# The output projection of a decoder step: each token tile's two column halves taken together instead of one half for all tiles first

## Chip, cores and metric

The kernel runs on one core of one Trainium2 chip. The metric is the device time of one execution in microseconds (us), lower is better. The inputs and all arithmetic are 32-bit floats.

## What is computed

One inference step of a one-layer decoder, for a prompt of 512 tokens and for 8 samples of 8 tokens each: 576 tokens with 1024 channels. Two mixing branches (a recurrent one and an attention) run side by side, their results are merged through sigmoid gates, projected, added to the residual and normalised, and a mixture of 64 experts follows. The part that the change touches is the third and fourth line of this cut:

```
merged = (jax.nn.sigmoid(P[..., OFF_GR:OFF_GF]) * (y_r.astype(x.dtype) @ p['w_br_r'])
          + jax.nn.sigmoid(P[..., OFF_GF:IN_COLS]) * (y_f @ p['w_br_f']))
x = x + g1[:, None] * (merged @ p['w_out'])
h2 = modulate(x, p['norm2_g'], sh2, sc2)
x = x + g2[:, None] * lax.map(lambda t: moe_ffn(t, p), h2)
y = rmsnorm(x, p['normf_g'])
```

`modulate` is an RMS norm over a token's 1024 channels, times a gain, plus a shift. So `h2` of a token needs all 1024 columns of its output product, and the routing of the experts needs `h2` of all tokens.

## The kernel before

The program is written by hand for each engine, with semaphores between them; nothing is moved by a scheduler. The 576 tokens lie in five tiles (`NTT` = 5), four of 128 rows and one of 64. What matters here is one stretch of the program, between the merging of the branches and the experts.

**TensorE** (the block with `project_out`, `turn_h2`, `router`). After the last gated product (L2319) it waits until all of `mergedT` is written (`mg_out`). Then it takes ten output products. Product q multiplies one token tile by one half of `w_out` (512 columns), in eight matmuls of 128x512 at L2330, into PSUM bank q % 3. Before the change the tile is q % 5 and the half is q // 5: all five tiles with columns 0 to 511, and then all five with columns 512 to 1023. A product q of 3 or more waits for `x1_done` to reach q - 2, which says that the product three earlier has been read out of its bank. Between the products of the second half TensorE also turns `h2` of a tile for use as a stationary operand (`turn_h2`, L2339) and takes the router's product of a tile (`router`, L2347). After those come the shared expert (L2371, L2378, L2385) and the routing tables.

**VectorE** (`added_out`). For each product it multiplies by the gate `bc2[0]` (L1557) and adds to the residual `x1` (L1558, which counts `x1_done`). When a tile has both halves, it works out `h2` of the tile in four instructions, L1566, L1568, L1569 and L1570 (which counts `h_ready`), with a sum of squares (L1042) and a square root (L1046) by **ScalarE** between them. ScalarE also copies the turned `h2` out of PSUM (L1037, `turned_h2`), in program order after the next tile's sum of squares.

**SyncE's DMA queue**. All loads of this stretch are issued by SyncE one behind the other, and a wait in front of one holds back all that follow. The weights go in numbered blocks into a ring of three slots (`wring`). Block 24 is the first half of `w_out`, in slot 0; block 25 is the second half, in slot 1; block 26 is the shared expert's gate and up weights, in slot 2; block 27 is its down weights, in slot 1 once block 25 is used. `landed(n)` makes TensorE wait for block n, and `block_used(n)` says what SyncE waits for before it overwrites one. The order of the issues around the change is this:

```
            weights(23)
            weights(24)
            sp.wait_ge(mg_out, DC)
            sp.wait_ge(mod_stored, 16 * 8)
            load(gain2, t['norm2_g'].rearrange("(a n) -> a n", a=1).broadcast_to([128, D]), bc_landed)
            for k, j in enumerate((2, 3, 4)):
                load(bc2[:, k, 0, :], modD[0:1, j * D:j * D + D].broadcast_to([128, D]), bc_landed)
                for b in range(NB):
                    load(bc2[8 * b:8 * b + 8, k, 1, :],
                         modD[b + 1:b + 2, j * D:j * D + D].broadcast_to([8, D]), bc_landed)
            weights(25)
            weights(26)
```

`gain2` and `bc2` lie where `w_brr`, an operand of the gated products, lay before, so their loads wait for `mg_out`. After block 26 follow nine more loads out of `modD` and one of `normf_g`, then block 27, then five stores of `h2` to memory and the load of `e_bias`.

Of the kernel before, what the change touches and what calls it, by code (L numbers as in the profile page):

```python
# [29 lines left out]
NTT = NTP + 1  # L30
# [34 lines left out]
def tile_rows(i):  # L65
    return 128 if i < NTP else NSM


def build(nc, t, o):

    ctx = ExitStack()
    with ctx:
# [22 lines left out]
        def sem(name):  # L95
            return ctx.enter_context(nc.semaphore(name))
# [184 lines left out]
        def block_used(n):  # L281

            if n < 4:
                return ada_ps, n + 1
            if n < 10:
                return pj_ps, sum((b - a) // 128 for a, b in in_cols[:n - 3])
            if n < 12:
                return v_ps, NTT + n - 10
            if n < 20:
                return ada_ps, n - 7  # L290
            if n < 24:
                return mg_ps, 16 * ((n - 20) // 2) + 15 + (n - 20) % 2
            if n < 26:
                return xo_ps, NTT * (n - 23)
            return sg_ps, NTT

        w_landed = [sem(f"w_landed{k}") for k in range(3)]
# [40 lines left out]
        xo_ps, x1_done = sem("xo_ps"), sem("x1_done")  # L338
# [11 lines left out]
        def yk_of(q, half):  # L350

            n = q % 3 + (half if q == NTT - 1 else 0)
            return n, k_landed[n], 64 * (10 if n == 2 else 11) + 16 * (q // 3 + 1)
# [32 lines left out]
        def _(sp):  # L386
# [11 lines left out]
            def weights(n):  # L398

                kind, j = blocks[n]  # L400
                slot, landed = wring[slot_of[n]], w_landed[slot_of[n]]
                if n >= 3:
                    s, v = block_used(max(m for m in range(n) if slot_of[m] == slot_of[n]))
                    sp.wait_ge(s, v)
                if kind == "ada":
                    src = t['w_ada'].rearrange("(p c) n -> p c n", c=DC)[:, :, 512 * j:512 * j + 512]
                elif kind == "in":
                    a, b = in_cols[j]
                    slot = slot[:, :, 0:b - a]
                    src = t['w_in'].rearrange("(p c) n -> p c n", c=DC)[:, :, a:b]  # L410
                elif kind == "gate":
                    src = t['w_in'].rearrange("(p c) n -> p c n", c=DC)[:, :, j:j + 512]
                elif kind == "out":
                    src = t['w_out'].rearrange("(c p) n -> p c n", p=128)[:, :, 512 * j:512 * j + 512]
                elif kind == "shared":
                    slot = slot.rearrange("p c n -> p (c n)")
                    load(slot[:, 0:2048].rearrange("p (c n) -> p c n", c=DC), t['w_sh_gate'].rearrange("(p c) n -> p c n", c=DC), landed)
                    slot, src = slot[:, 2048:4096].rearrange("p (c n) -> p c n", c=DC), t['w_sh_up'].rearrange("(p c) n -> p c n", c=DC)
                elif kind == "down":
                    slot, src = wdown, t['w_sh_down'].rearrange("(p c) n -> p c n", c=2)  # L420
                load(slot, src, landed)
# [343 lines left out]
        def _(act):  # L765
            n = [0]
# [9 lines left out]
            def done(ins, s):  # L776

                signalled[s.name] = signalled.get(s.name, 0) + 1
                ins.then_inc(s, 1)
                act.wait_ge(s, signalled[s.name])  # L780
# [251 lines left out]
            def turned_h2(i):  # L1032
                T = tile_rows(i)
                for half in range(2):
                    act.wait_ge(tr1, 12 + 2 * i + half + 1)
                    src = psum[:, 4 + 2 * (i % 2) + half, 0:4 * T].rearrange("p (c s) -> p c s", c=4)
                    act.activation(hT[:, 4 * half:4 * half + 4, 128 * i:128 * i + T], src, ACT.Copy).then_inc(ev1, 1)  # L1037

            for i in range(NTT):
                r = tile_rows(i)  # L1040
                act.wait_ge(x1_done, NTT + i + 1)
                done(act.activation(h2[0:r, i, :], x1[0:r, i, :], ACT.Square, accum_out=ss[0:r, i:i + 1]), sq1)  # L1042
                if i >= 1:
                    turned_h2(i - 1)
                act.wait_ge(ms1, 1 + i + 1)
                act.activation(rstd[0:r, i:i + 1], rstd[0:r, i:i + 1], ACT.Sqrt).then_inc(sqrt1, 1)  # L1046
# [109 lines left out]
        def _(dve):  # L1156
            n = [0]

            def then(ins):

                n[0] += 1
                ins.then_inc(order_dve, 1)
                dve.wait_ge(order_dve, n[0])
# [3 lines left out]
            def done(ins, s):  # L1167

                signalled[s.name] = signalled.get(s.name, 0) + 1
                ins.then_inc(s, 1)  # L1170
                dve.wait_ge(s, signalled[s.name])
# [378 lines left out]
            for kind, r in ((0, 128), (1, NSM)):  # L1550
                then(dve.scalar_tensor_tensor(bc2[0:r, 2, kind, :], bc2[0:r, 2, kind, :], 1.0, gain2[0:r], ALU.add, ALU.mult))
            def added_out(q):
                i, half = q % NTT, q // NTT
                r, kind = tile_rows(i), i // NTP
                dve.wait_ge(xo_ps, q + 1)
                c = slice(512 * half, 512 * half + 512)
                then(dve.tensor_tensor(xo_tmp[0:r], psum[0:r, q % 3, :], bc2[0:r, 0, kind, c], ALU.mult))  # L1557
                done(dve.tensor_tensor(x1[0:r, i, c], x1[0:r, i, c], xo_tmp[0:r], ALU.add), x1_done)  # L1558

            for q in range(NTT):  # L1560
                added_out(q)
            for i in range(NTT):
                added_out(NTT + i)
                r, kind = tile_rows(i), i // NTP
                dve.wait_ge(sq1, 5 + i + 1)
                dve.tensor_scalar(rstd[0:r, i:i + 1], ss[0:r, i:i + 1], 1.0 / D, EPS, ALU.mult, ALU.add).then_inc(ms1, 1)  # L1566
                dve.wait_ge(sqrt1, 1 + i + 1)
                then(dve.reciprocal(rstd[0:r, i:i + 1], rstd[0:r, i:i + 1]))  # L1568
                then(dve.scalar_tensor_tensor(h2p[0:r], x1[0:r, i, :], rstd[0:r, i:i + 1], bc2[0:r, 2, kind, :], ALU.mult, ALU.mult))  # L1569
                done(dve.tensor_tensor(h2[0:r, i, :].rearrange("t (s p c) -> t p s c", s=2, c=4),  # L1570
                                       h2p[0:r].rearrange("t (p s c) -> t p s c", s=2, c=4),
                                       bc2[0:r, 1, kind, :].rearrange("t (p s c) -> t p s c", s=2, c=4), ALU.add), h_ready)
# [212 lines left out]
        def _(pe):  # L1785
            def landed(n):

                pe.wait_ge(w_landed[slot_of[n]], landed_at[n])
                return wring[slot_of[n]] if n < 27 else wdown
# [64 lines left out]
            for j in range(6):  # L1854
                w = landed(4 + j)
# [7 lines left out]
            w = landed(10)  # L1863
# [8 lines left out]
            w = landed(11)  # L1872
# [449 lines left out]

            pe.wait_ge(mg_out, DC)
            def project_out(q):
                i, w = q % NTT, landed(24 + q // NTT)
                r = tile_rows(i)
                if q >= 3:
                    pe.wait_ge(x1_done, q - 2)
                for a in range(DC):
                    ins = pe.matmul(psum[0:r, q % 3, :], mergedT[:, a, 128 * i:128 * i + r], w[:, a, :], start=(a == 0), stop=(a == DC - 1))  # L2330
                ins.then_inc(xo_ps, 1)

            def turn_h2(i):
                T = tile_rows(i)
                pe.wait_ge(h_ready, 5 + i + 1)
                if i >= 2:
                    pe.wait_ge(ev1, 12 + 2 * (i - 1))
                for c in range(DC):
                    ins = pe.transpose(psum[:, 4 + 2 * (i % 2) + c // 4, T * (c % 4):T * (c % 4) + T], h2[0:T, i, 512 * (c // 4) + c % 4:512 * (c // 4) + 512:4], ident[0:T, 0:T])  # L2339
                    if c % 4 == 3:  # L2340
                        ins.then_inc(tr1, 1)

            def router(i):
                T = tile_rows(i)
                pe.wait_ge(ev1, 12 + 2 * i + 2)
                for c in range(DC):
                    ins = pe.matmul(psum[0:T, 3, NE * i:NE * i + NE], hT[:, c, 128 * i:128 * i + T], w_rt[:, c, :],  # L2347
                                    start=(c == 0), stop=(c == DC - 1))
                ins.then_inc(lg_ps, 1)

            for q in range(NTT):
                project_out(q)
            for i in range(NTT):
                project_out(NTT + i)
                if i >= 2:
                    router(i - 2)
                if i >= 1:
                    turn_h2(i - 1)
            router(NTT - 2)
# [3 lines left out]
            w, wd = landed(26).rearrange("p c n -> p (c n)"), landed(27).rearrange("p c n -> p (c n)")  # L2363
# [139 lines left out]
            for q, i in enumerate(yk_order):  # L2503
                r = tile_rows(i)
                pe.wait_ge(mix_ready, q + 1)
                for half in range(2):
                    n, landed, v = yk_of(q, half)
# [27 lines left out]
```

## Time and profile before

| what | value |
|---|---|
| time, median of 3 runs | 2105.56 us (2103.05 to 2109.26) |
| the profiled execution | 2109.45 us |
| its span, first to last instruction | 2107.8 us |
| mean granted TensorE clock in it | 0.909 |
| TensorE busy in it | 1861.4 us (88%) |
| the ten output products (L2330) | 70.0 us busy, from 1233.0 to about 1310 us |

Times inside the program are counted from the span's start. The trace shows two records for each 32-bit matmul of the program, so eight matmuls stand as x16. A granted clock of 1.00 is 2.4 GHz, one of 0.50 is 1.2 GHz. A timeline row says when a group began, how long it took, its engine, line and operation, and in brackets the idle time of the engine just before it and what ended it.

### The profile page before, as it was taken

What the parts mean: (1) busy time and instruction counts of PE and PEld (TensorE: products, weight loads), DVE (VectorE), ACT (ScalarE), POOL (GpSimd) and SP (SyncE); (2) the same over time, 40 slices, a digit from 0 to 9 for tenths busy, and PEclk for the clock granted to TensorE, in tenths of its full rate; (3) what the DMA queues carried; (4) which work ended last, traced back from release to release, by engine and by line L of the source; (5) the groups of instructions that cost most, each with busy time, mean ns of one, the idle gap of its engine ahead of it and who ended that gap; (6) DMA issues with size and microseconds to landing.
All of it is one profiled execution on the core that took longest, in us unless ns stands there. A gap on an engine that the chain in (4) does not pass through costs nothing.

```text
span 2107.8 us, 33125 instructions
## 1 busy us (share of the span) xinstructions
PE 1861.4 (88%) x12253; PEld 1235.7 (59%) x12253; DVE 655.5 (31%) x1293; ACT 401.6 (19%) x942; POOL 328.9 (16%) x545
## 2 busy tenths in 40 slices
PE   3899987688887599999799999898999999999967
PEld 0677632377773365555477755565666666666642
DVE  2421028434323644444100114551111111111137
ACT  1110024111111233444100002101111111111121
POOL 3000000133300100333100000001222222222210
PEclk9799987688875599999899999879999999999988
DMA  9012135100000513998802041016999999999976
GB/s 305 32 60 90 41 114 192 68 2 2 2 22 11 195 52 114 313 332 305 309 0 80 0 160 37 29 41 267 393 380 393 383 372 387 388 386 388 382 252 262
DMA packets 125608, 397.49 MB, mean 189 GB/s; under 512 B 29746, under 2 KB 31796, under 8 KB 103865
## 3 DMA queue, kind: packets, MB, share of 16 engines
q1 hardware_dynamic: 100218, 333.52, 41.9%
q0 software_dynamic: 25280, 62.46, 8.5%
q8 instruction: 75, 1.23, 0.2%
q14 instruction: 35, 0.29, 0.0%
HBM read 382.16 MB, written 36.54 MB: 199 GB/s over the span
## 4 chain that ended last, share of the span: by engine, by line
PE 72%; DMA 11%; DVE 10%; ACT 3%; issue 3%; SPq 1%; POOL 1%; ACTq 0%; DVEq 0%; POOLq 0%
PE psum L2443 11%; PE psum L2319 9%; PE psum L1849 9%; DMA arena<-in_w_exp_up 8%; PE psum L2330 3%; PE psum L2448 3%; PE psum L2473 3%; PE psum L2208 2%; PE psum L2262 2%; PE psum L1869 2%; PE psum L2479 2%; PE psum L2224 1%; PE psum L2226 1%; PE psum L2163 1%; PE psum L2162 1%
## 5 line engine op out<-in xcount | busy, mean ns | idle before, releaser
L2443 PE MATMUL psum<-arena 128*128 128x256 f32 x1024 | 232.8, 384 | 6.7 <-DMA arena<-in_w_exp_up 5.8
L2443 PEld LDWEIGHTS psum<-arena 128*128 128x128 f32 x1024 | 193.5, 191 | 57.8 <-issue 29.1
L2319 PE MATMUL psum<-arena 128*128 128x288 f32 x768 | 191.6, 412 | 15.1 <-DMA arena<-in_w_in 10.8
L1849 PE MATMUL psum<-arena 128*128 128x292 f32 (+1 forms) x736 | 183.5, 411 | 0.3 <-ACT arena L800 0.3
L2319 PEld LDWEIGHTS psum<-arena 128*128 128x128 f32 x768 | 147.9, 193 | 58.5 <-issue 15.7
L1849 PEld LDWEIGHTS psum<-arena 128*128 128x128 f32 (+1 forms) x736 | 136.8, 186 | 46.8 <-issue 5.7
L681 POOL TENSOR_TENSOR arena<-arena 64x256 f32<-64x256 f32 x102 | 74.6, 731 | 504.6 <-DVE arena L1319 436.7
L1709 DVE TENSOR_TENSOR arena<-arena,psum 128x256 f32<-128x256 f32 x64 | 22.8, 357 | 333.9 <-ACT arena L1086 333.9
L2448 PE MATMUL psum<-arena 128*64 128x256 f32 x1024 | 117.8, 379 | 2.4 <-issue 1.0
L2473 PE MATMUL psum<-arena 128*128 128x512 f32 x256 | 115.2, 592 | 0.0
L2448 PEld LDWEIGHTS psum<-arena 128*64 128x64 f32 x1024 | 83.8, 134 | 46.4 <-issue 24.5
L700 POOL DMA_DIRECT2D arena<-in_cache_v x128 | 68.7, 537 | 226.9 <-issue 222.6
L1086 ACT ACTIVATE arena<-psum 128x256 f32<-128x256 f32 x64 | 21.3, 333 | 315.0 <-PE psum L2443 218.9
L2208 PEld LDWEIGHTS psum<-arena 128*128 128x128 f32 x512 | 54.3, 140 | 44.1 <-issue 36.7
L2208 PE MATMUL psum<-arena 128*128 128x128 f32 x512 | 71.4, 280 | 8.9 <-ACT arena L982 5.1
L2473 PEld LDWEIGHTS psum<-arena 128*128 128x128 f32 x256 | 46.3, 191 | 46.1 <-issue 46.1
L2479 PE MATMUL psum<-arena 128*64 128x512 f32 x256 | 62.0, 601 | 10.9 <-ACT arena L1093 10.9
L2330 PE MATMUL psum<-arena 128*128 128x512 f32 (+1 forms) x160 | 70.0, 593 | 1.7 <-DVE arena L1546 1.7
L1544 DVE TENSOR_TENSOR arena<-psum,arena 128x576 f32<-128x576 f32 x16 | 12.2, 759 | 190.1 <-PE psum L2319 190.1
L724 POOL COPY arena<-arena 128x1 int32 (+1 forms) x66 | 12.1, 183 | 364.9 <-PE psum L2431 172.7
L1100 ACT ACTIVATE arena<-psum 128x512 f32<-128x512 f32 x64 | 38.1, 596 | 156.2 <-PE psum L2473 93.2
L1340 DVE TENSOR_TENSOR arena<-arena,psum 128x512 f32<-128x512 f32 (+1 forms) x42 | 28.9, 689 | 91.9 <-PE psum L1992 91.9
(487 smaller groups left out, 2742.6 us busy)
## 6 DMA issues: line engine op xcount, KB each, us to landing
arena<-in_w_exp_gate SPq DMA_DIRECT2D x64, 1024.0 KB, 7.7
arena<-in_w_exp_up SPq DMA_DIRECT2D x64, 1024.0 KB, 11.3
arena<-in_w_exp_down SPq DMA_DIRECT2D x64, 1024.0 KB, 11.9
arena<-in_cache_v POOLq DMA_DIRECT2D x128, 256.0 KB, 5.4
arena<-in_cache_k SPq DMA_DIRECT2D x128, 256.0 KB, 5.2
arena<-in_w_ada SPq DMA_DIRECT2D x12, 2048.0 KB, 21.7
arena<-in_w_in SPq DMA_DIRECT2D x10, 2048.0 KB, 8.6
arena<-ykD SPq DMA_DIRECT2D x3, 3072.0 KB, 17.1
```

The lines of the kernel that those rows point to most:

```text
L681: ins = pool.tensor_tensor(ML[g][sl], AT[i % 2][sl, 4 * g:4 * g + 4, sl], level[sl, m, sl].unsqueeze(1).broadcast_to([64, 4, 64]), ALU.mult)
L700: pool.dma_start(vpage[q % 5][:, k:k + 1, :], t['cache_v'].rearrange("n s h d -> n s (h d)")[bass.ds(page, 1)] .rearrange("n s c -> s n c" ...
L1849: ins = pe.matmul(psum[0:M, banks[k], 0:NCOL // 2], w[:, c, :], hT[:, c, NCOL // 2 * k:NCOL // 2 * (k + 1)], start=(c == 0), stop=(c == DC ...
L1869: ins = pe.matmul(psum[0:r, 6 + i % 2, :], hT[:, c, 128 * i:128 * i + r], w[:, c, :], start=(c == 0), stop=(c == DC - 1))
L2208: ins = pe.transpose(psum[:, j % 2, 128 * k:128 * k + 128], kpage[q % 3][:, k, 128 * p:128 * p + 128], ident)
L2262: ins = pe.matmul(psum[rows[p], 7, 0:128], PTs[a % 2][:, 4 * g + k, rows[p]], vpage[q % 5][:, k, 128 * p:128 * p + 128], start=(g + k == 0 ...
L2319: ins = pe.matmul(psum[:, b0 + half, 0:NT // 2], w[:, a, col], src[:, a, NT // 2 * half:NT // 2 * (half + 1)], start=(a == 0), stop=(a == ...
L2330: ins = pe.matmul(psum[0:r, q % 3, :], mergedT[:, a, 128 * i:128 * i + r], w[:, a, :], start=(a == 0), stop=(a == DC - 1))
L2443: ins = pe.matmul(psum[:, 2, EFF * k:EFF * k + EFF], hgT[0][:, c, :], wgu[0][:, k, c, :], start=(c == 0), stop=(c == DC - 1))
L2448: ins = pe.matmul(psum[64 * g:64 * g + 64, 3, 0:EFF].rearrange("s (k f) -> s k f", k=2), hgT_n[:, c % 4, 64 * (c // 4):64 * (c // 4) + 64] ...
L2473: ins = pe.matmul(psum[:, 5 + half, :], acteT[0][:, c, :], wdn[0][:, c, 512 * half:512 * half + 512], start=(c == 0), stop=(c == 1))
L2479: ins = pe.matmul(psum[64 * g:64 * g + 64, 5 + g, :], act_n[:, 64 * c:64 * c + 64], wdn[1][:, c, 512 * g:512 * g + 512], start=(c == 0), s ...
```

## The change

The products are numbered anew: product q now takes tile q // 2 and half q % 2. TensorE, VectorE and ScalarE's waits follow that numbering, and SyncE's wait for the use of block 24 is renumbered too. TensorE's router product of tile i - 2 now stands between the two products of tile i. No instruction is added or taken away on any engine, and neither the order nor the waits of SyncE's DMA issues in this stretch change.

```
@@ block_used @@
             if n < 26:
-                return xo_ps, NTT * (n - 23)
+                return xo_ps, 2 * NTT - 1 + (n - 24)
@@ ScalarE @@
             for i in range(NTT):
                 r = tile_rows(i)
-                act.wait_ge(x1_done, NTT + i + 1)
+                act.wait_ge(x1_done, 2 * i + 2)
@@ VectorE @@
             def added_out(q):
-                i, half = q % NTT, q // NTT
+                i, half = q // 2, q % 2
...
-            for q in range(NTT):
-                added_out(q)
             for i in range(NTT):
-                added_out(NTT + i)
+                added_out(2 * i)
+                added_out(2 * i + 1)
@@ TensorE @@
             def project_out(q):
-                i, w = q % NTT, landed(24 + q // NTT)
+                i, w = q // 2, landed(24 + q % 2)
...
-            for q in range(NTT):
-                project_out(q)
             for i in range(NTT):
-                project_out(NTT + i)
+                project_out(2 * i)
                 if i >= 2:
                     router(i - 2)
+                project_out(2 * i + 1)
                 if i >= 1:
                     turn_h2(i - 1)
             router(NTT - 2)
```

On TensorE, at the start of the output products, the program before has these instructions in a row; `w_landed0` and `w_landed1` are the landings in slot 0 (first half of `w_out`) and slot 1 (second half), and instructions that wait for nothing are left out as x7.

```order
L2330 MATMUL psum<-arena 128x512 [waits w_landed0,mg_out]
L2330 MATMUL psum<-arena 128x512 x7
L2330 MATMUL psum<-arena 128x512 [waits w_landed0]
L2330 MATMUL psum<-arena 128x512 x7
L2330 MATMUL psum<-arena 128x512 [waits w_landed0]
L2330 MATMUL psum<-arena 128x512 x7
L2330 MATMUL psum<-arena 128x512 [waits x1_done,w_landed0]
L2330 MATMUL psum<-arena 128x512 x7
```

In the changed program, whose lines stand one lower here, the same place reads:

```order
L2329 MATMUL psum<-arena 128x512 [waits w_landed0,mg_out]
L2329 MATMUL psum<-arena 128x512 x7
L2329 MATMUL psum<-arena 128x512 [waits w_landed1]
L2329 MATMUL psum<-arena 128x512 x7
L2329 MATMUL psum<-arena 128x512 [waits w_landed0]
L2329 MATMUL psum<-arena 128x512 x7
L2329 MATMUL psum<-arena 128x512 [waits x1_done,w_landed1]
L2329 MATMUL psum<-arena 128x512 x7
```

What moved is the first use of slot 1: it was the sixth product, and it is the second.

On TensorE, at the end of the output products, from the last instructions that differ (L2339 turns `h2`, L2347 is the router), the program before has:

```order
L2330 MATMUL psum<-arena 64x512 [waits x1_done,w_landed1]
L2330 MATMUL psum<-arena 64x512 x7
L2347 MATMUL psum<-arena 128x64 [waits ev1]
L2347 MATMUL psum<-arena 128x64 x7
L2339 MATMUL psum<-arena 128x128 [waits ev1,h_ready]
L2339 MATMUL psum<-arena 128x128 x7
```

The changed program has at that place:

```order
L2329 MATMUL psum<-arena 64x512 [waits x1_done,w_landed0]
L2329 MATMUL psum<-arena 64x512 x7
L2346 MATMUL psum<-arena 128x64 [waits ev1]
L2346 MATMUL psum<-arena 128x64 x7
L2329 MATMUL psum<-arena 64x512 [waits x1_done,w_landed1]
L2329 MATMUL psum<-arena 64x512 x7
L2338 MATMUL psum<-arena 128x128 [waits ev1,h_ready]
L2338 MATMUL psum<-arena 128x128 x7
```

The router's product of the third tile stood behind the last output product and now stands ahead of it. Behind these rows both programs have the same instructions in the same order.

## Rows read from the trace of the kernel before

**Rows 1.** The page: engine TensorE, and the chain that ended last by engine.

```profile
PE 1861.4 (88%) x12253; PEld 1235.7 (59%) x12253; DVE 655.5 (31%) x1293; ACT 401.6 (19%) x942; POOL 328.9 (16%) x545
PE 72%; DMA 11%; DVE 10%; ACT 3%; issue 3%; SPq 1%; POOL 1%; ACTq 0%; DVEq 0%; POOLq 0%
```

**Rows 2.** Timeline of TensorE, 1225 to 1400 us.

```profile
1232.99 48.77 PE L2330 MATMUL psum<-arena 128*128 128x512 f32 x112 [1.70 <-DVE arena L1546]
1282.31 1.23 PE L2339 MATMUL psum<-arena 128*128 128x128 f32 x8 [0.55 <-DVE arena L1570]
1283.38 7.04 PE L2330 MATMUL psum<-arena 128*128 128x512 f32 x16
1290.26 1.89 PE L2347 MATMUL psum<-arena 128*128 128x64 f32 x16
1291.99 1.16 PE L2339 MATMUL psum<-arena 128*128 128x128 f32 x8
...
1309.72 2.00 PE L2347 MATMUL psum<-arena 128*128 128x64 f32 x16
1311.55 1.16 PE L2339 MATMUL psum<-arena 128*128 128x128 f32 x8
1313.65 2.00 PE L2347 MATMUL psum<-arena 128*128 128x64 f32 x16 [0.94 <-ACT arena L1037]
1316.54 1.22 PE L2339 MATMUL psum<-arena 64*128 64x64 f32 x8 [0.89 <-DVE arena L1570]
...
1322.22 9.84 PE L2371 MATMUL psum<-arena 128*128 128x256 f32 x32 [2.01 <-ACT arena L1052]
...
1337.58 7.10 PE L2371 MATMUL psum<-arena 128*128 128x256 f32 x32
```

**Rows 3.** Timeline of SyncE's DMA issues, 1180 to 1480 us.

```profile
1232.96 0.33 SPq L388 DMA_DIRECT2D arena<-in_norm_g  x1
1233.34 9.71 SPq L388 DMA_DIRECT2D arena<-modD  x27
1243.10 0.41 SPq L388 DMA_DIRECT2D arena<-in_w_out  x1
1243.57 0.57 SPq L388 DMA_DIRECT2D arena<-in_w_sh_gate  x1
1244.18 0.43 SPq L388 DMA_DIRECT2D arena<-in_w_sh_up  x1
...
1309.82 0.36 SPq L388 DMA_DIRECT2D arena<-in_w_sh_down  x1
```

**Rows 4.** DMA issues of 1242 to 1262 us: count, size, time to landing.

```profile
arena<-in_w_out SPq DMA_DIRECT2D x1, 2048.0 KB
arena<-in_w_sh_gate SPq DMA_DIRECT2D x1, 1024.0 KB, 11.1
arena<-in_w_sh_up SPq DMA_DIRECT2D x1, 1024.0 KB, 13.0
```

**Rows 5.** Timeline of VectorE, 1225 to 1420 us.

```profile
1247.21 2.48 DVE L1551 SCALAR_TENSOR_TENSOR arena<-arena 128x1024 f32<-128x1024 f32 x2 [14.28 <-DMA arena<-modD]
...
1250.45 0.69 DVE L1558 TENSOR_TENSOR arena<-arena 128x512 f32<-128x512 f32 x1
...
1315.21 1.27 DVE L1570 TENSOR_TENSOR arena<-arena 64x1024 f32<-64x1024 f32 x1
```

**Rows 6.** Stretches of the trace: length, engines' busy time, clock, DMA share, GB/s.

```profile
1035.00:1043.00 8.00, 7.52 (x20) 5.55 (x21) 0.00 (x0) 0.00 (x0) 0.00 (x0) 0.63 1.03 397
1136.00:1138.00 2.00, 1.99 (x5) 1.48 (x6) 0.00 (x0) 0.00 (x0) 0.00 (x0) 0.62 1.03 384
1138.00:1140.00 2.00, 2.00 (x6) 1.39 (x5) 0.00 (x0) 0.00 (x0) 0.00 (x0) 0.52 1.05 393
1318.00:1320.00 2.00, 1.76 (x16) 1.76 (x16) 0.00 (x0) 0.19 (x1) 1.94 (x3) 0.50 1.02 418
```

**Rows 7.** Timeline of TensorE, 1020 to 1235 us: the idle times ahead.

```profile
1035.48 46.68 PE L2319 MATMUL psum<-arena 128*128 128x288 f32 x180 [10.82 <-DMA arena<-in_w_in]
1136.01 95.27 PE L2319 MATMUL psum<-arena 128*128 128x288 f32 x384 [4.25 <-issue]
```

## The prediction

> **What bounds the kernel now.** I began with the page. TensorE is busy for 88% of the span, and the chain that ended last runs on it for 72% [rows 1]. So a microsecond in which TensorE stands still costs a microsecond, unless the stretch is one where something else ends last. Then I read TensorE's timeline through the stretch of the change [rows 2]. The reader is to see how full it already is: seven products run without a break from 1232.99 us, 112 records in 48.77 us, and up to the end of the tenth product at 1309.72 us the only idle time is the 0.55 us before the first turning of `h2`. After 1309.72 us the picture is another one: short pieces with 0.94, 0.89 and 2.01 us of idle time between them, released by ScalarE and VectorE. There the chain through `h2` of the last tile ends last. Third, I read SyncE's issues of the same stretch [rows 3], because the change alters when each half of `w_out` is first needed.
>
> **Products one and two: the new wait.** A product takes 48.77 x 16 / 112 = 6.97 us [rows 2], so the first one ends at 1232.99 + 6.97 = 1239.96 us. Before, the second half of `w_out` is first used by the sixth product, near 1232.99 + 5 x 6.97 = 1267.8 us. Now the second product uses it, at 1239.96 us. But this half is issued only at 1243.10 us [rows 3], behind the load of the norm's gain and 27 loads out of `modD` that need 9.71 us of SyncE's time and that themselves begin when the gated products are done. Nothing in the change moves these issues. So a wait is certain, and the question is its length.
>
> The trace gives no landing time for this load. It gives two behind it in the same queue [rows 3, 4]: the shared gate weights, issued at 1243.57 us, land 11.1 us later at 1254.7 us, and the up weights, issued at 1244.18 us, land 13.0 us later at 1257.2 us. One transfer of 1024 KB thus adds 2.5 us where the DMA engines are full. If transfers end in the order of issue, `w_out` landed one such step before the gate weights, at about 1252.2 us. Two bounds: it moves 2048 KB, at the same pace 5.0 us, and can't start before its issue is over at 1243.5 us, so not before 1248.5 us; and I take the gate weights' 1254.7 us as the late end. VectorE's release by `modD` at 1247.21 us [rows 5] speaks for the middle, since the loads ahead of `w_out` were still arriving then, and 1247.2 + 5.0 is 1252.2 us again. I take 1252.2 us: the wait is **12.2 us**, between 8.5 and 14.7 us.
>
> The Trainium skill has a price for a load by itself ("DMA: Bandwidth & Descriptors", its section on the cost of one DMA: about 2.0 us fixed plus the bytes over 436 GB/s). By that alone the load would take 6.8 us and land near 1250.3 us, and the wait would be an estimate of 10.3 us. The rows behind it in the queue are later than this figure allows for, and they decide.
>
> Behind the waiting product stands everything else on TensorE; VectorE waits for the products, and SyncE for the last of them. Meanwhile VectorE does what it did: it starts at 1247.21 us on `modD` and has added the first product at 1251.1 us [rows 5]. Before, this delay of VectorE was covered by products two and three; in the change it lies inside TensorE's own wait and costs nothing more.
>
> **The clock after the wait.** The trace holds two idle times of TensorE ahead of dense work. Before 1035.48 us it stood still for 10.82 us [rows 7], and in the eight microseconds from 1035 us on the granted clock was 0.63 [rows 6]: 0.37 x 8 = 3.0 us lost, less 0.2 us that fall in the last of the idle time, makes 2.7 us. After 4.25 us of idle time [rows 7] the clock was 0.62 and 0.52 in two stretches of 2 us [rows 6], 1.7 us lost. The wait here is as long as the first, and the products are as dense, so I take **2.7 us**, between 1.7 and 3.0 us.
>
> The Trainium skill says the same of direction ("TensorE: Matmul & The Clock Gate", the table in "Why this matters for your kernels": avoid idle gaps between matmul bursts, or the array goes back to half rate), and so it speaks against this change. If it did not hold here, the 2.7 us would drop out; both idle times above agree with it.
>
> **The router product that moves.** The third tile's router product began at 1309.72 us, when the tenth product was over, and it lay beside the chain of the last tile: that chain needs until 1316.54 us, 6.82 us, and in them TensorE had only the router products of the third and fourth tile and one turning to do [rows 2]. Now it stands ahead of the tenth product, on the full path. It costs what one costs among products, 1291.99 - 1290.26 = **1.7 us** [rows 2]. Its former place becomes idle time.
>
> **The wait that goes.** The 0.55 us before the first turning [rows 2] came from there being one product (6.97 us) between the tile's last product and its turning. Now there are two, 13.9 us, for the same chain of VectorE and ScalarE. So **0.55 us** is gained, and the later turnings stay free. VectorE's additions wait behind this chain, but a bank is needed again only three products later, 21 us, so the banks don't hold TensorE back.
>
> **What stays.** From the end of the tenth product on, the same instructions wait for the same things: two VectorE additions, the sum of squares, the root, the two passes that end with L1570 near 1316.5 us [rows 5], turning, router, shared expert. Block 27 is issued at 1309.82 us, when the tenth product is over [rows 3], and the stores of `h2` and the load of `e_bias` follow it; in the change as well. All this moves as one block. I cost it at nothing, with one uncertainty. The clock had fallen to 0.50 at 1318 us [rows 6], and the shared expert's first group took 9.84 us instead of the 7.10 us of a later one [rows 2]. When the clock falls there may differ in another run: up to 2.7 us either way.
>
> **Sum.** 12.2 + 2.7 + 1.7 - 0.55 = 16.1 us. On the profiled execution's 2109.45 us that is 2125.5 us. That execution lies above the runs' median of 2105.56 us, and nothing in the terms depends on this, so on the median it is 2121.6 us.
>
> **Rivals.**
> 1. *The load lands with or behind the gate weights.* If the transfers share the DMA engines instead of ending in order, `w_out` is there at 1254.7 us or later, at most with the up weights at 1257.2 us: a wait of 14.7 to 17.2 us and 2124.1 to 2126.6 us. For it speaks that twice the bytes are split over the same engines; against it, that gate and up are 2.5 us apart, what one of them needs. The Trainium skill ("DMA: Bandwidth & Descriptors", "Queues, rings and completion order") states that completion does not follow the order of issue strictly; no run here shows that yet. Chance 0.12.
> 2. *The wait is shorter and the clock holds.* The load lands near 1248.5 us, 8.5 us of wait, and the clock costs only 1.7 us at the restart and doesn't fall at 1318 us: 8.5 + 1.7 + 1.7 - 0.55 - 2.7 = 8.7 us, 2114.2 us. Against it stands the release by `modD` at 1247.21 us. Chance 0.08.
> 3. *Not slower: the wait is absorbed.* If the stretch from 1309.72 us on were bound by something that comes at a fixed time, not by the tenth product, the delay would vanish in its idle time. The idle times there are 0.94 + 0.89 + 2.01 = 3.8 us [rows 2], and each would have to be such a fixed time. It decides only if the delay before it is below about 10 us, since 3.8 us off the sum still leaves 12 us. For a gain in time the second half must lie in slot 1 before 1239.96 us, which its issue at 1243.10 us excludes; and even then the sum would be 1.7 - 0.55 = +1.2 us, less 2.7 us if the clock stays up at 1318 us, or 2104 us, no change that can be told. Chance of within 0.3% 0.04, of faster 0.01.
>
> That leaves 0.75 for the forecast itself, with a range of its own from 2116 to 2126 us.
>
> **How the numbers follow.** The likeliest time is 2121.5 us. With the short bounds the sum is 8.7 us (rival 2), with the long ones 14.7 + 3.0 + 1.7 - 0.55 + 2.7 = 21.6 us: 2114.2 to 2127.1 us. The runs before spread by 3 us about their median, so I widen by one to two at each end: 2113 to 2129 us. Only rival 3 and the far end of rival 1 lie outside. A change of over 0.3%, 6.3 us, is about what a measurement of this kernel can tell from none; all cases but rival 3 are slower by more than that: slower 0.95, same 0.04, faster 0.01.
>
> **What the changed profile would show.** TensorE idle for about 12 us after 16 records of the output product, released by the DMA of `in_w_out`; granted clock near 0.5 in the first 4 to 6 us of the second product; the first turning without idle time; the tenth product ending near 1309.7 + 16.1 = 1325.8 us; then the same 6.8 us to the last turning. I would be wrong if the second product began before 1248 us or after 1257 us, if the clock stayed at 1.00 behind the wait, or if the distance from the tenth product's end to the shared expert shrank by more than 3 us.

## The result and the profile after

The changed kernel took 2120.09 us in the median of 14 runs (2111.61 to 2131.31), the kernel before 2105.61 us in the median of 14 (2098.54 to 2114.31). The ratio is 1.0065, 95% interval 1.0046 to 1.0084: slower by 14.5 us in the medians, by 9.7 to 17.7 us in the interval.

TensorE's timeline of the changed kernel, 1225 to 1400 us, answers to [rows 2]. The program's lines stand one or two lower: L2329 is the output product, L2338 the turning, L2346 the router, L2369 the shared expert.

```profile
1226.82 7.15 PE L2329 MATMUL psum<-arena 128*128 128x512 f32 x16 [1.70 <-DVE arena L1546]
1246.31 23.96 PE L2329 MATMUL psum<-arena 128*128 128x512 f32 x48 [12.34 <-DMA arena<-in_w_out]
1270.11 1.11 PE L2338 MATMUL psum<-arena 128*128 128x128 f32 x8
...
1313.10 7.09 PE L2329 MATMUL psum<-arena 128*64 128x512 f32 x16
1320.12 1.23 PE L2338 MATMUL psum<-arena 128*128 128x128 f32 x8
1324.06 3.60 PE L2346 MATMUL psum<-arena 128*128 128x64 f32 x16 [2.71 <-ACT arena L1037]
...
1333.29 9.41 PE L2369 MATMUL psum<-arena 128*128 128x256 f32 x32 [2.01 <-ACT arena L1052]
```

The reader is to see three things. One product of 16 records stands alone, and then TensorE waits 12.34 us for the second half of `w_out`. The next three products need 23.96 us, 8.0 each, where the seven of before needed 6.97 each. And at the end the fourth tile's router product comes behind 2.71 us of idle time and takes 3.60 us, where it was 0.94 and 2.00 us.

SyncE's issues in the changed kernel's timeline answer to [rows 3]:

```profile
1226.79 0.33 SPq L388 DMA_DIRECT2D arena<-in_norm_g  x1
1227.16 9.70 SPq L388 DMA_DIRECT2D arena<-modD  x27
1236.92 0.41 SPq L388 DMA_DIRECT2D arena<-in_w_out  x1
1237.38 0.57 SPq L388 DMA_DIRECT2D arena<-in_w_sh_gate  x1
```

As before, the second half is issued 10.1 us after the products may begin. Stretches of the changed kernel, with the granted clock as the third figure from the end, answer to [rows 6]:

```profile
1240.00:1244.00 4.00, 0.00 (x0) 0.00 (x0) 2.63 (x3) 0.00 (x0) 0.00 (x0) 0.50 1.04 368
1248.00:1252.00 4.00, 4.00 (x6) 1.69 (x5) 0.00 (x0) 0.00 (x0) 0.00 (x0) 0.50 0.99 401
1254.00:1256.00 2.00, 2.00 (x6) 0.84 (x5) 0.00 (x0) 0.00 (x0) 0.00 (x0) 1.00 0.16 61
1320.00:1324.00 4.00, 1.36 (x9) 1.04 (x8) 1.51 (x3) 2.23 (x5) 0.00 (x0) 1.00 0.66 150
1324.00:1326.00 2.00, 1.94 (x10) 1.94 (x10) 1.81 (x3) 0.08 (x2) 0.00 (x0) 0.54 0.96 295
```

The clock is at its lower level, 1.2 GHz, within the wait and still some 6 us behind it. It is up again until 1324 us and down from there on, beside the fourth tile's router product.

**A ruler for the small terms.** Executions of one kernel spread widely, by 15.8 us before and 19.7 us after, so terms of 1 to 5 us can't be read from whole times. In the profiles the distance from the start of the first output product to the start of the shared expert's first product can be read instead. It is 1322.22 - 1232.99 = 89.23 us before [rows 2] and 1333.29 - 1226.82 = 106.47 us after: 17.24 us more. From the first product to the end of the span it is 2107.8 - 1233.0 = 874.8 us and 2118.9 - 1226.8 = 892.1 us, 17.3 us more: nothing was given back later. The profiled execution of the changed kernel came to the first product 6.2 us earlier, through a part that is the same in both, and so its span is only 11.1 us longer.

### The profile page after: what moved, and what is told of

It reads as the page before. It is cut to its first block, busy times and chain, and to the rows that moved or that the text cites. A ratio compares the mean times of both kernels' runs of the same rounds, so it can differ in the third digit from the quotient of the medians.

```text
span 2118.9 us, 33125 instructions
## 1 busy us (share of the span) xinstructions
PE 1856.6 (88%) x12253; PEld 1235.5 (58%) x12253; DVE 654.9 (31%) x1293; ACT 401.2 (19%) x942; POOL 328.9 (16%) x545
## 4 chain that ended last, share of the span: by engine, by line
PE 72%; DMA 11%; DVE 9%; issue 3%; ACT 3%; SPq 1%; POOL 1%; ACTq 0%; DVEq 0%; POOLq 0%
PE psum L2441 11%; PE psum L2318 9%; PE psum L1848 9%; DMA arena<-in_w_exp_up 7%; PE psum L2446 3%; PE psum L2329 3%; PE psum L2471 3%; PE psum L2207 2%; PE psum L2477 2%; PE psum L2261 2%; PE psum L1868 2%; SPq L388 1%; PE psum L2223 1%; PE psum L2225 1%; PE psum L2511 1%
## 5 line engine op out<-in xcount | busy, mean ns | idle before, releaser
L2318 PE MATMUL psum<-arena 128*128 128x288 f32 x768 | 190.3, 410 | 14.5 <-DMA arena<-in_w_in 10.3
L1848 PEld LDWEIGHTS psum<-arena 128*128 128x128 f32 (+1 forms) x736 | 137.4, 187 | 47.2 <-issue 5.5
L2329 PE MATMUL psum<-arena 128*128 128x512 f32 (+1 forms) x160 | 73.6, 615 | 14.0 <-DMA arena<-in_w_out 12.3
L2329 PEld LDWEIGHTS psum<-arena 128*128 128x128 f32 (+1 forms) x160 | 29.1, 186 | 53.6 <-issue 38.1
## 6 DMA issues: line engine op xcount, KB each, us to landing
arena<-in_w_exp_up SPq DMA_DIRECT2D x64, 1024.0 KB, 14.2
```

The lines of the kernel that those rows point to most:

```text
L1848: ins = pe.matmul(psum[0:M, banks[k], 0:NCOL // 2], w[:, c, :], hT[:, c, NCOL // 2 * k:NCOL // 2 * (k + 1)], start=(c == 0), stop=(c == DC ...
L2318: ins = pe.matmul(psum[:, b0 + half, 0:NT // 2], w[:, a, col], src[:, a, NT // 2 * half:NT // 2 * (half + 1)], start=(a == 0), stop=(a == ...
```

## The experiments

Each distance in this section is the ruler's, first output product to shared expert's first product, unless another is named.

**The load issued early, in the changed kernel.**

```
+            weights(25)
             sp.wait_ge(mg_out, DC)
             sp.wait_ge(mod_stored, 16 * 8)
...
-            weights(25)
             weights(26)
```

> The changed kernel, with block 25 (second half of w_out) issued before the wait for mg_out, so ahead of the gain and the modD loads instead of behind them. Theory A (the late landing costs the time: 12.3 us of wait and 3.0 us at the lower clock behind it): the wait of the second product goes, the clock stays at 1.00 through the ten products, and what is left over the kernel before is the moved router product (1.7 us) less the 0.55 us: 1 to 3 us slower than before, about 14 us faster than the changed kernel. Rival B (tile by tile itself costs, through banks, additions or the router between the products): the time stays near the changed kernel's, over 10 us slower than before. Rival C (the 2 MB now compete with loads that are on the path): bc2 lands later, and VectorE starts later than 14.6 us after the last merged row.

TensorE's timeline:

```profile
1228.94 27.79 PE L2329 MATMUL psum<-arena 128*128 128x512 f32 x64 [1.70 <-DVE arena L1546]
1256.56 1.11 PE L2338 MATMUL psum<-arena 128*128 128x128 f32 x8
...
1306.58 1.23 PE L2338 MATMUL psum<-arena 128*128 128x128 f32 x8
1310.52 3.68 PE L2346 MATMUL psum<-arena 128*128 128x64 f32 x16 [2.71 <-ACT arena L1037]
...
1319.81 9.06 PE L2369 MATMUL psum<-arena 128*128 128x256 f32 x32 [2.01 <-ACT arena L1052]
```

Four products run without a break. The distance is 90.87 us, 1.64 us above before and 15.6 us below the changed kernel. 2103.99 us in the median of 12 runs, ratio to before 0.9985 (0.9971 to 1.0000). So the slowdown is the landing of one load, and B falls. VectorE was released by the modD loads 16.1 us after the first product began, where it was 14.2 us [rows 2, 5], as C said, but TensorE didn't wait for it. Nor is the early load shown to be the cause: in the four other profiled executions with the same early issue, further below, this distance lay between 13.9 and 16.0 us, and with the load at its old place between 14.2 and 15.5 us.

**The wait alone, in the kernel before.**

```
                 ins.then_inc(xo_ps, 1)
+                if q == 0:
+                    landed(25)
```

> The kernel before, half by half as it was, with one more wait: TensorE waits for block 25 behind the first output product. Nothing else differs. Theory A: idle for about 12.3 us, about 3 us lost at a clock of 0.50 behind it, so 15 us slower than before, a little less than the changed kernel's distance plus nothing for the router. Rival B: under 5 us slower, since later slack takes the delay back.

```profile
1235.88 7.15 PE L2330 MATMUL psum<-arena 128*128 128x512 f32 x16 [1.70 <-DVE arena L1546]
1256.45 44.86 PE L2330 MATMUL psum<-arena 128*128 128x512 f32 x96 [13.42 <-DMA arena<-in_w_out]
...
1341.72 8.65 PE L2373 MATMUL psum<-arena 128*128 128x256 f32 x25 [2.01 <-ACT arena L1052]
```

The order of the products is that of before; only the wait is added, here 13.42 us long. The distance is 105.84 us, 16.6 us more than before: the wait, and 3.2 us behind it. 2119.80 us in the median of 9 runs, ratio 1.0058 (1.0038 to 1.0077). The wait by itself makes the changed kernel's time.

**The load issued later still.** In the changed kernel `weights(26)` stands ahead of `weights(25)`.

> The changed kernel with block 26 (shared gate and up, 2 MB) issued ahead of block 25 instead of behind it. If transfers of one queue end in the order of issue, w_out lands 5.0 us later than in the changed kernel: a wait of 17.3 to 17.9 us, the whole 5 us slower, the clock's loss unchanged near 3 us. If transfers share the engines, the wait grows by less than 2 us. If the delay is taken back later, the time stays.

```profile
1223.79 7.15 PE L2329 MATMUL psum<-arena 128*128 128x512 f32 x16 [1.70 <-DVE arena L1546]
1249.19 23.03 PE L2329 MATMUL psum<-arena 128*128 128x512 f32 x48 [18.25 <-DMA arena<-in_w_out]
```

The wait grew by 5.9 us to 18.25 us: 2 MB put ahead delay this load by about what 2 MB need, so these transfers end in the order of issue. Of the 5.9 us, 0.8 us are not theirs: the modD loads ahead of them released VectorE 15.3 us after the first product began, where it was 14.5 us in the changed kernel. The three products behind the wait took 23.03 us instead of 23.96 us, so the clock cost 0.9 us less, and the distance is 111.5 us, 5.0 us above the changed kernel's. The whole time, 2121.89 us in 5 runs, ratio 1.0080 (1.0052 to 1.0109), doesn't show these 5 us clearly.

**The router product put back.**

```
                 project_out(2 * i)
+                project_out(2 * i + 1)
                 if i >= 2:
                     router(i - 2)
-                project_out(2 * i + 1)
```

> The changed kernel with the router product of tile i - 2 behind the second product of tile i, where it stood before. Theory A: the wait and the clock behind it stay (12.3 and 3.0 us). The tenth product ends 1.7 us earlier, and the tail has the third tile's router product again in its idle time, so that the clock falls later there as it did before: 1.7 us from the router and 0.7 us from the fourth tile's router product, 2.4 us faster than the changed kernel. Rival: the router products cost the same in either place, no difference over 0.5 us between the first output product and the shared expert.

```profile
1247.91 23.89 PE L2329 MATMUL psum<-arena 128*128 128x512 f32 x48 [13.13 <-DMA arena<-in_w_out]
...
1319.57 2.00 PE L2346 MATMUL psum<-arena 128*128 128x64 f32 x16
1321.40 1.16 PE L2338 MATMUL psum<-arena 128*128 128x128 f32 x8
1323.51 2.00 PE L2346 MATMUL psum<-arena 128*128 128x64 f32 x16 [0.94 <-ACT arena L1037]
```

The distance is 104.44 us, 2.0 us less than in the changed kernel although this wait was 0.8 us longer: 2.8 us for moving the router product, near the 2.4 us expected. The fourth tile's router product is back at 0.94 us of idle time and 2.00 us. The whole time shows none of it: 2122.16 us in 7 runs, ratio 1.0063 (1.0035 to 1.0090).

**The wait filled with work.** The added matmuls write PSUM bank 7, which nobody reads at that time.

```
                 ins.then_inc(xo_ps, 1)
+                if q == 0:
+                    for a in range(13):
+                        pe.matmul(psum[:, 7, :], mergedT[:, a % DC, 0:128], w[:, a % DC, :], start=True, stop=True)
```

> The changed kernel with 13 added 128x512 matmuls behind the first output product, into a PSUM bank that nobody reads; they fill 11.3 us of the wait and change no result. If the lower clock behind the wait comes from TensorE standing still, it stays at 1.00 and products two to four take 20.9 us instead of 23.96 us, 3.0 us less, while the second product starts where it did: the distance from the first product to the shared expert falls from 106.5 to 103.4 us. If the clock falls for another reason, the distance stays.

TensorE's timeline, with the added matmuls at L2333:

```profile
1239.81 7.15 PE L2329 MATMUL psum<-arena 128*128 128x512 f32 x16 [1.70 <-DVE arena L1546]
1246.79 11.34 PE L2333 MATMUL psum<-arena 128*128 128x512 f32 x26
1258.96 20.91 PE L2329 MATMUL psum<-arena 128*128 128x512 f32 x48 [0.83 <-DMA arena<-in_w_out]
```

And a stretch just behind the wait:

```profile
1258.00:1262.00 4.00, 3.17 (x8) 1.43 (x8) 0.00 (x0) 0.00 (x0) 0.00 (x0) 1.00 1.02 421
```

The second product still starts only when `w_out` lands, 19.15 us after the first, but the clock is at 1.00 and the next three products take 20.91 us: 3.05 us less than in the changed kernel, by the clock alone. The distance is 1342.24 - 1239.81 = 102.43 us, 4.0 us less than in the changed kernel. Of the 1.0 us beyond those 3.05 us, 0.3 us is an earlier landing and 0.7 us the tail, where the fourth tile's router product took 2.78 us instead of 3.60 us. The whole time, 2121.63 us in 10 runs, ratio 1.0063 (1.0037 to 1.0090), again doesn't show it; the profiled execution reached the first product 13.0 us later than that of the changed kernel, through the same instructions.

**The controls and the versions that follow from them.** The early load in the kernel before, half by half:

> The kernel before, half by half, with block 25 issued ahead of the wait for mg_out. The early load alone, a control for e1_half_early. Theory A: nothing uses the second half before the sixth product, so the distance from the first output product to the shared expert stays 89.2 us and the time stays within 0.3% of before. Rival: the early 2 MB slow the gated products or bc2, over 2 us in that distance.

Distance 89.22 us, as before to 0.01 us; 2106.60 us in 10 runs, ratio 1.0000 (0.9977 to 1.0022). The early load costs nothing and, without an early use, brings nothing.

The changed kernel with the load early and the router product back:

> The changed kernel with both repairs: block 25 issued early, and the router product back behind the second product. From the first output product to the shared expert 90.87 us of e1_half_early less 2.4 us for the router, 88.5 us; that is the 89.23 us of before less the 0.55 us of its first turning. In the whole time this can't be told from before: within 0.3%.

Distance 1324.47 - 1236.74 = 87.73 us, 1.5 us below before instead of the 0.7 us expected. 2103.04 us in 12 runs, ratio 0.9991 (0.9970 to 1.0013): not to be told from before. On the ruler tile by tile is then a little shorter by itself, once the load is there; this is one profiled execution of each.

The tail filled. The gate product of the shared expert's first tile goes where TensorE stood still, and the up product behind the last router product. Both write PSUM bank 1, which no output product uses any more. The load is early and the router product back as above:

```
...
+            gate_up_shared(0, (0,))
             router(NTT - 2)
             turn_h2(NTT - 1)
             router(NTT - 1)
+            gate_up_shared(0, (1,))
```

> e6_early_router_back, and the shared expert's gate and up products of the first tile are taken earlier, into bank 1: the gate half between the turning of the fourth tile and its router product, where TensorE stood still, and the up half behind the last router product, without the wait for the router's sigmoid. The second router product ends 1.3 us later, the clock stays up longer, and the first transposes of the shared expert's activations come when VectorE has done its first part of the routing. From the first output product to these transposes 2 us less than in e6; in the whole time about 2 us, 0.1%, which 5 rounds may not show.

TensorE's timeline, with the gate and up products at L2363 and the transposes of the activations at L2385:

```profile
1303.88 1.16 PE L2338 MATMUL psum<-arena 128*128 128x128 f32 x8
1304.88 3.63 PE L2363 MATMUL psum<-arena 128*128 128x256 f32 x16
1308.36 1.89 PE L2346 MATMUL psum<-arena 128*128 128x64 f32 x16
1310.18 1.17 PE L2338 MATMUL psum<-arena 64*128 64x64 f32 x8
1311.83 1.15 PE L2346 MATMUL psum<-arena 128*64 128x64 f32 x16 [0.48 <-ACT arena L1037]
1312.90 3.74 PE L2363 MATMUL psum<-arena 128*128 128x256 f32 x16
1323.75 0.67 PE L2385 MATMUL psum<-arena 128*128 128x128 f32 x2 [7.11 <-DVE arena L1578]
```

The clock now stays up through the tail (the last router product takes 1.15 us, it was 1.97 us in the changed kernel), and TensorE waits 7.11 us for VectorE, which is the bound here. The transposes come 97.3 us after the first product, only 0.4 us sooner than the 97.6 us without the filling, not 2 us. The gain appears behind them: the copy of the ranks' count comes 121.3 us after the first product, where it was 124.3 us without the filling and 127.2 us before, and the first expert's product after 197.1 us, where it was 201.7 and 204.5 us. 2098.81 us in the median of 12 runs, ratio 0.9963 (0.9944 to 0.9982). One of the twelve executions took 3620.45 us; the ratio leaves it out.

The filling alone, in the kernel before, and the filled kernel again:

> The kernel before, half by half and with block 25 where it was, with only the shared expert's gate and up products of the first tile taken earlier as in e9_tail_filled. If the tail alone made e9_tail_filled faster, the distance from the first output product to the copy of the ranks' count falls from 127.2 us by the 3.0 us that lie between e6 and e9, to 124.2 us, and the time falls by 3 to 7 us, nearly what e9 reached; the order of the products then hardly matters. If the tile by tile order is needed for it, the time stays at that of before.

> The kernel of e9_tail_filled once more, unchanged, since one of its twelve executions took 3620 us. If its 0.37% is real, the ratio to before lies again between 0.994 and 0.998, and the distance from the first output product to the copy of the count is 121.3 us within 1 us. If the 3620 us belong to the program, another execution takes as long.

Filling alone: the count came after 123.1 us, 4.1 us sooner than before instead of the 3.0 us expected. At the first expert's product, after 201.5 us, 3.0 us of this are left, and at the end of the span, after 874.8 us, nothing. 2102.92 us in 12 runs, ratio 0.9988 (0.9973 to 1.0004): between the two expectations. The filled kernel again: count after 121.4 us, first expert's product after 197.0 us, 2098.73 us in the median of 12 runs, ratio 0.9964 (0.9944 to 0.9984). No execution was long this time (2089.69 to 2110.01), so the 3620 us stay unexplained. With early load, router back and tail filled, the tile by tile order is faster than the kernel before by 0.36%, and its median lies 1% below that of the changed kernel. How much of it is the order isn't shown by whole times: the intervals of the filling alone (0.9973 to 1.0004) and of the filled kernel (0.9944 to 0.9984) overlap.

## Why the prediction was right

**The wait.** Forecast 12.2 us from the pace of two loads behind it in the queue; it was 12.34 us. In the two other kernels with the same issues it was 13.42 and 13.13 us, so the lower end of its range (8.5 us) was never near. That transfers end in the order of issue was assumed there. The changed kernel's own profile bears it out: its gate weights landed 11.4 us after their issue at 1237.38 us, at 1248.8 us, one step of 2.5 us behind the start of the second product. The load put later shows it too. Rival 1 falls by this.

What moved the wait from kernel to kernel lies ahead of this load. VectorE's release by the modD loads in the changed kernel:

```profile
1241.31 2.48 DVE L1551 SCALAR_TENSOR_TENSOR arena<-arena 128x1024 f32<-128x1024 f32 x2 [14.55 <-DMA arena<-modD]
```

The second product started 1246.31 - 1241.31 = 5.00 us later. With the wait alone, the router back and the wait filled it was 5.06, 5.01 and 4.98 us (VectorE's release at 1251.39, 1242.90 and 1253.98 us), and 10.10 us where 4 MB instead of 2 MB stood behind the modD loads (release at 1239.09 us). So the prediction's other way to 1252.2 us, this release and 5.0 us for 2 MB, was the exact one. The release itself came 14.2 to 15.5 us after the first product in these five kernels. So on the length of the wait the forecast of 12.2 us was lucky by up to about 1 us.

One sign of being wrong in the prediction came true by its letter: the second product began at 1246.31 us, and 1248 us was the bound. The bounds are times of the profiled execution before, and the changed one came to the first product 6.2 us earlier. Counted from the first product they are 15.0 and 24.0 us, and it was 19.49 us.

**The clock.** Forecast 2.7 us from the restart after 10.82 us of idle time; it was 3.0 us (23.96 us against 20.91 us with the wait filled). Behind 18.25 us of wait the same products lost 2.1 us (23.03 us), so the cost of one restart varies by about 1 us. The level fell within the wait, to 0.50, and stood at 1.00 when it was filled. Rival 2 falls: neither the wait nor the clock was cheaper. The rule of the Trainium skill that was weighed there ("TensorE: Matmul & The Clock Gate", "Why this matters for your kernels", no idle gaps between bursts) agrees with both kernels, the changed one and the one with the wait filled.

**The router product and the removed wait.** Forecast +1.7 and -0.55 us. The first turning indeed starts without idle time, and the last turnings do so up to the tenth product. From the first product to the turning behind the tenth it is 1320.12 - 1226.82 = 93.30 us, and 1311.55 - 1232.99 = 78.56 us before [rows 2], where a router product of 1.83 us stood ahead of that turning: 16.6 us more once it is taken off. The terms with their measured sizes give 12.34 + 3.0 + 1.73 - 0.55 = 16.5 us.

**What was said to stay.** Here the prediction missed a small term. It called the former place of the router product idle time and costed it at nothing. With it gone, TensorE stood still for 2.71 us instead of 0.94 us, the clock fell as the fourth tile's router product began, this took 3.60 us instead of 2.00 us, and the last turning came late by 0.7 us: from the turning behind the tenth product to the shared expert 13.17 us, and 1322.22 - 1309.72 = 12.50 us from the tenth product's end before. The prediction named the clock there as uncertain in both directions, not as a consequence of the move. Router back removed both parts, 1.73 and 0.7 us; the other 0.4 us of its 2.8 us lie ahead of the tenth product's end, and their cause is open. These 0.7 us are the clock's and not the gap's: with the wait filled the gap was 2.71 us too, but the clock fell later, the router product took 2.78 us, and the tail took 12.51 us as before. The sum is 17.24 us against a forecast of 16.1 us. The fall of the clock at 1318 us, put at up to 2.7 us either way, came to little: the shared expert's first group took 9.41 us, where it was 9.84 us.

**The size of the whole.** On the medians it is 14.5 us. The 17.3 us of the profile lie inside the interval of 9.7 to 17.7 us, so the runs don't tell the two apart. That the forecast of 2121.5 us is only 1.4 us from the median is partly luck: by the ruler it was 1 us short, and the median lies below what the ruler gives. Rival 3, a delay absorbed later, falls: the distance to the end of the span grew by 17.3 us, and the wait alone in the kernel before cost as much. The idle time that rival 3 counted, 3.8 us, leaves out 0.48 us before the last router product at 1318.24 us; with it the sum less all idle time is 11.8 us instead of 12 us, and the argument stands.

**What stays open.** Tile by tile with both repairs is 1.5 us shorter on the ruler than before, of which 0.55 us is the removed wait. Another 0.5 us lie in the ten products (69.06 us instead of 69.56 us in the two timelines, each product counted from its start to the start of what follows, or to its end where a gap follows), and their cause wasn't looked for. The rest is in the tail, from the tenth product's end to the shared expert, 12.17 us instead of 12.50 us; there the last router product took 1.70 us instead of 1.97 us. Why the filled tail gains 4.6 us by the first expert's product in the changed order and only 3.0 us in the order of before wasn't separated either.

## What to carry to other kernels

Before an order of work is changed so that an operand is used sooner, find that operand's load in the queue's own order and read when it is issued and what lies ahead of it: a load issued at 1243.1 us can't serve a product at 1240.0 us, however short it is. Where nothing shows the landing, the landings of the loads around it in the same queue bound it well: here the load landed 5.0 us behind the last one ahead of it and 2.5 us before the next one behind it. And work that lies in a gap of TensorE is not free to move: here the clock stayed up for the piece behind the gap in all eight profiled executions with the work in it (2.00 us or less), and fell in all four without (2.78 to 3.68 us).

## What the runs showed of the hardware that was not expected

Eleven kernels (before, after and nine more, one of them run twice) have the same TensorE instructions up to the output products, and reached the first output product between 1223.8 and 1239.8 us in their twelve profiled executions. That spread of 16 us is as large as the effect of this change and lies ahead of it; it is there already where the gated products begin, between 1026.5 and 1042.3 us. Its cause isn't shown.

Behind a gap of 2.71 us on TensorE, with small matmuls before it, the clock was at 0.54 in the following 2 us, while a gap of 0.94 us left the next router product at 2.00 us. The longer gap doesn't always cost the same: in four kernels with it (2.70 or 2.71 us) the router product behind it took 3.60, 3.68, 3.68 and 2.78 us.

One execution of 24 of the filled kernel took 3620 us, 1.7 times the others. It did not come again.
